# The down-projection of a conv-FFN as a seven-product block algorithm on three token groups

## The chip, the cores and the metric

One Trainium2 chip, one of its cores. The metric is device time in microseconds (us) of one execution of the whole kernel, which is one layer of a streaming encoder on 2048 prompt tokens and 64 sample tokens in float32.

## The reference, cut to what matters

```python
D_MODEL, D_FF, CONV_W = 1024, 2816, 3            # 2048 + 64 = 2112 tokens

def conv_ffn(x, buf, w_up, conv_w, conv_b, w_down):
    t = x.shape[1]
    u = x @ w_up                                  # (t, 2 * D_FF)
    ext = jnp.concatenate([buf.astype(u.dtype), u], axis=1)
    c = conv_b
    for k in range(CONV_W):
        c = c + ext[:, k:k + t] * conv_w[k]
    gate, val = jnp.split(c, 2, axis=-1)
    h = jax.nn.gelu(gate, approximate=True) * val
    return h @ w_down, ext[:, -(CONV_W - 1):]

# in the layer, after attention and its output projection (w_out):
f, conv_p = conv_ffn(rmsnorm(xp, g_ffn_pre), zero_buf, w_up, conv_w, conv_b, w_down)
xp = xp + rmsnorm(f, g_ffn_post)
```

The change is in `h @ w_down` and in what stands around it: a product of 1024 x 2816 weights with 2816 x 2112 activations, a norm over the 1024 outputs of each token, and the residual addition.

## The kernel before, in words

Activations lie transposed, features on the 128 partitions and tokens along the free axis. Every float32 matmul is done in three: an operand x is split into `hi` (x rounded to fp32r by ScalarE) and `lo` (x - hi, by VectorE), and TensorE adds hi*hi, hi*lo and lo*hi in PSUM. So each operand costs ScalarE one rounding and VectorE one subtraction, called its *remainder* below.

The program has, one after the other, the input projection, attention, the output projection (TensorE line L2471, five token blocks of 424 columns), the up-projection (L2533) and the down-projection (L2554). All engines run programs written out in order, and semaphores join them. SP issues all loads and stores of these parts on one queue, in program order; a `wait_ge` on any engine holds everything behind it.

The up-projection already is a seven-product block algorithm (Strassen's in Winograd's form). It runs in 44 *quads* of 7 products of 24 matmuls with 264 columns: quads 0 to 21 for the first token half, 22 to 43 for the second. `sums` (VectorE) forms the weight sums of each quad, `up_weights` rounds them (ScalarE) and takes the remainders (VectorE), and the `mix_...` functions add the products. At quad 22, the *turn*, new activations are loaded (`load_left`, `load_right`), summed (`x_sums`), rounded (`x_round`) and split (`x_low`). Weights of two pairs (quads 22 and 23, `BACK`) are kept in DRAM and fetched by `fetch_weights`. Quads store 2112 tokens of h in DRAM (`keep_h`). Late norm work (`late_first`, `late_square`, GpSimd's `add_square`) goes through quads 1 to 20.

The down-projection runs over 5 blocks of 424 tokens (the last has 416), 8 output tiles m of 128 features and 2 halves of the 2816 inputs (11 tiles of 128 each). One (m, half) is a chunk: 33 matmuls, a weight load of 704 KB (`load_down`, two buffers), one rounding on ScalarE (L2820) and one remainder on VectorE (L3098), each 128 x 1408. All of a block's h is split once, in 22 pieces (L2835, L3103), as the block before finishes with its buffers. After the second half of m ScalarE squares the tile (L2588) and copies it to `y` (L2843); GpSimd adds the squares (L2433). In the next block TensorE sums them over partitions (L2481), ScalarE takes the root (L2604), VectorE the reciprocal (L2891) and then eight pairs of a scaling (L3202) and a residual addition (L3205). After the last block the same stands at the end of the kernel (L3230, L3238).

```python
            for b in range(BLOCKS):
                for m in range(KD):
                    for half in range(2):
                        c = 2 * KD * b + 2 * m + half
                        if m == KD - 1 and b < LAST:
                            for k in range(half * HALF, (half + 1) * HALF):
                                h_low(b + 1, k)
                        if c + 2 < 2 * KD * BLOCKS:
                            down_weights(c + 2)
```

These lines are VectorE's order. Ahead of the up-projection, in the output projection's first block, SP loads the output weights (`load_out`), block 1's input (`load_a`) and x (`load_x`); in its last block ScalarE both evacuates output tiles (`out_tile`, L2588 and L2596) and prepares the first quad (`x_round`, `up_weights`).

Of the kernel before, what the change touches and what calls it, by code (L numbers as in the profile page):

```python
# [17 lines left out]
ALU = mybir.AluOpType  # L18
# [5 lines left out]
P = 128  # L24
# [1821 lines left out]
def mix_and_ffn(nc, d, mix, attend, old_sems):  # L1846
# [5 lines left out]
    with ExitStack() as ctx:  # L1852
# [3 lines left out]
        def sem(name):  # L1856
# [27 lines left out]
        H_LATER = (35608, 35608 + TB)  # L1884
        H_AT = [lo + TB * x for lo, a, z in ((25432, 0, 5), (31792, 0, 4), (0, 0, 4), (6336, 0, 14), (0, 4, 14), (31792, 4, 9))
                for x in range(a, z)]
        H_FREE = (1,) + (2,) * 4 + (4,) * 8 + (5,) * 4 + (6,) * 5
# [3 lines left out]
            [(16512, 3 * KH * P), (25856, 3 * KH * P)] + [(at, TB) for at in (*H_LATER, *H_AT)]  # L1891
# [75 lines left out]
        def operands_of(at):  # L1967
            return area[:, at:at + HALF * P].rearrange("p (k m) -> p k m", k=HALF)

        H_GROUPS = ((0, 5, 12272), (5, 10, 22456), (10, 12, 24576), (12, 13, 14392), (13, 15, 18048), (15, 22, 28824))  # L1970
        h_raw = [tiles_of(at, z - a, TB) for a, z, at in H_GROUPS]
        h_first = [rounded(room, TB * x, TB) for x in range(2)]
        h_later = [rounded(area, at, TB) for at in H_LATER]
        h_place = [rounded(area, at, TB) for at in H_AT]

        def h_hi(b, k):
            return (h_later if b else h_first)[0] if k == 0 else h_place[2 * k - 2]

        def h_lo(b, k):
            return (h_later if b else h_first)[1] if k == 0 else h_place[2 * k - 1]  # L1980

        wd_raw = [operands_of(at) for at in (16640, 15232)]
        y = [tiles_of(5632, KD, TB, rest), tiles_of(9024, KD, TB, rest)]
        x1d = tiles_of(0, KD, TB, room)

        def h_tile(k):
            g = next(g for g, (a, z, _) in enumerate(H_GROUPS) if a <= k < z)
            return h_raw[g][:, k - H_GROUPS[g][0]]

# [36 lines left out]
        h_in = [sem(f"mf_h_in{g}") for g in range(6)]  # L2026
        h_hi_made = sem("mf_h_hi_made")
        h_split = sem("mf_h_split")
        k_free = sem("mf_k_free")
        wd_in = [sem("mf_wd_in0"), sem("mf_wd_in1")]  # L2030
# [3 lines left out]
        y_out = [sem("mf_y_out0"), sem("mf_y_out1")]  # L2034
# [39 lines left out]
        def down_chunk(b, m, half):  # L2074
            return DC + 2 * KD * b + 2 * m + half

        sq_down = [tiles_of(2 * TB, 2, TB, room), tiles_of(19072, 2, TB)]
# [9 lines left out]
        for b in range(BLOCKS):  # L2087
            for j in range(KD):
                squares["down", b, j] = len(squares)

        def square_place(what):
            return (sq_down[min(what[1], 1)] if what[0] == "down" else sq)[:, squares[what] % 2]
# [36 lines left out]
        def _(sp):  # L2129
# [76 lines left out]
            def load_down(c):  # L2206
                m, half = c // 2 % KD, c % 2
                sp.dma_start(wd_raw[half], d["w_down"][2 * m + half]).then_inc(wd_in[half], 16)

            def load_h(b, g):  # L2210
                a, z, _ = H_GROUPS[g]
                col, n = cols(b)
                sp.dma_start(h_raw[g][:, :, 0:n], d["h_rows"][:, a:z, col:col + n]).then_inc(h_in[g], 16)
# [91 lines left out]
            for q in range(QUADS):  # L2305
                nxt, turn, last = q + 2 < QUADS, q == KF - 1, q == QUADS - 1
                if last:
                    sp.wait_ge(h_out, stores_of_h(KF))
                    load_down(0)
                for t in late_x1(q):  # L2310
                    late_first(t)
# [9 lines left out]
                if last:  # L2321
                    load_h(0, 0)
# [4 lines left out]
                if last:  # L2327
                    load_h(0, 1)
# [7 lines left out]
                if last:  # L2336
                    for g in range(2, 5):
                        load_h(0, g)
                    load_down(1)
# [3 lines left out]
                if last:  # L2343
                    load_h(0, 5)
# [29 lines left out]
            def load_x1(b):  # L2374
                col, n = cols(b)
                sp.wait_ge(y_made, KD * b) if b else sp.wait_ge(chunk_done, down_chunk(0, KD - 1, 0) + 1)
                sp.dma_start(x1d[:, :, 0:n], d["x1_scr"][:, :, col:col + n]).then_inc(x1_in, 16)

            def keep_y(b, part):
                col, n = cols(b)  # L2380
                of = slice(KH * part, KH * (part + 1))
                sp.wait_ge(y_made, KD * b + KH * (part + 1))
                sp.dma_start(d["y"][:, of, col:col + n], y[b % 2][:, of, 0:n]).then_inc(y_out[b % 2], 16)

            for b in range(BLOCKS):
                for m in range(KD):
                    for half in range(2):
                        c = 2 * KD * b + 2 * m + half
                        if c + 2 < 2 * KD * BLOCKS:
                            sp.wait_ge(w_split, UW_C + c + 1)  # L2390
                            load_down(c + 2)
                    if b == 0 and m == 4:
                        keep_h(QUADS - 1)
                        sp.dma_start(d["conv_p"], halo[:]).then_inc(conv_out, 16)
                        sp.dma_start(d["conv_s"], halo_s[:]).then_inc(conv_out, 16)
                    if b == 1 and m == 0:
                        sp.wait_ge(sq_added, squares["down", 0, KD - 1] + 1)
                        load_x1(0)
                        sp.wait_ge(h_out, stores_of_h(QUADS))
                    if b < LAST and m in (2, 3, 4):  # L2400
                        if m == 2:
                            sp.wait_ge(h_split, KF * (b + 1))
                        for g in range(2 * m - 4, 2 * m - 2):
                            load_h(b + 1, g)
                    if b and m in (3, 5):
                        keep_y(b - 1, (m - 3) // 2)
                    if b and m == 5:
                        load_x1(b)
# [1024 lines left out]
```

## Time and profile before

| | us |
|---|---|
| median of 3 runs (2635.35 to 2637.81) | 2635.36 |
| the profiled execution | 2632.94 |
| its span, first to last instruction | 2631.1 |
| TensorE busy | 2544.0 (97%) |
| VectorE busy | 1924.6 (73%) |
| ScalarE busy | 1289.3 (49%) |
| GpSimd busy | 474.5 (18%) |

The span is the time from the first to the last instruction of the profiled execution. Busy times are sums over the whole span; stages differ. In the down-projection, from 2109.00 to 2614.50, VectorE is busy for 249.23 of 505.50 us. In rows of the profile PE is TensorE, PEld its weight loads, DVE VectorE, ACT ScalarE, POOL GpSimd and SPq the queue that issues DMA.

### The profile page before, as it was taken

The numbers are of one execution on the slowest core, as the hardware profiler recorded it, in microseconds if no ns is written. First come the engines' busy times: TensorE is split into PE (matmuls) and PEld (weight loads), VectorE is DVE, ScalarE is ACT, GpSimd is POOL, SyncE is SP. The second block draws the span as 40 slices with busy tenths as digits, with TensorE's granted clock in tenths as the row PEclk, the third lists the DMA queues.
The fourth block names the chain that finished last, engine by engine and source line by source line (L and its number), as shares of the span: only waits on it lengthen the run. The fifth ranks groups of instructions, "written<-read, shape, count | busy, mean of one in ns | idle before, by whom it ended". The sixth has DMA issues, their size and how long they took to land. (4 is left out here: it accounts for less than half of the span.)

```text
span 2631.1 us, 42786 instructions
## 1 busy us (share of the span) xinstructions
PE 2544.0 (97%) x15721; PEld 2347.8 (89%) x15721; DVE 1924.6 (73%) x2629; ACT 1289.3 (49%) x2477; POOL 474.5 (18%) x367
## 2 busy tenths in 40 slices
PE   8999978899999999999999999999999999999997
PEld 7999955577777779999999999899999999999997
DVE  6877668787877864978888887988887755455454
ACT  5444258576767773454444443544444534334242
POOL 1111041243444434440010000000000011111111
PEclk9999989899999999999999999999999999999999
DMA  7666556544444424556443335322222454654633
GB/s 217 229 223 226 197 181 173 106 86 82 83 83 78 82 90 156 172 187 235 159 133 104 115 111 199 137 86 78 74 77 87 148 196 139 244 175 171 237 132 120
DMA packets 225556, 382.12 MB, mean 145 GB/s; under 512 B 57285, under 2 KB 162469, under 8 KB 223525
## 3 DMA queue, kind: packets, MB, share of 16 engines
q1 hardware_dynamic: 225348, 379.44, 46.6%
q8 instruction: 120, 1.97, 0.3%
q14 instruction: 88, 0.71, 0.1%
HBM read 272.84 MB, written 107.30 MB: 144 GB/s over the span
## 5 line engine op out<-in xcount | busy, mean ns | idle before, releaser
L2533 PE MATMUL mf_ps<-mf_rounded,mix_rest_rounded 128*128 128x264 f32 x4752 | 675.3, 285 | 0.8 <-DVE mf_area L3021 0.8
L2533 PEld LDWEIGHTS mf_ps<-mf_rounded,mix_rest_rounded 128*128 128x128 f32 x4752 | 618.8, 189 | 2.1 <-DVE mf_area L3021 1.0
L2554 PE MATMUL mf_ps<-mf_rounded,mix_rest_rounded 128*128 128x424 f32 (+1 forms) x2616 | 505.2, 354 | 0.7 <-DVE mf_rounded L3103 0.7
L2554 PEld LDWEIGHTS mf_ps<-mf_rounded,mix_rest_rounded 128*128 128x128 f32 x2616 | 491.0, 188 | 12.9 <-issue 1.3
L3098 DVE TENSOR_TENSOR mix_rest_rounded<-mf_area,mix_rest_rounded 128x1408 fp32r<-128x1408 f32 x80 | 129.8, 1623 | 245.4 <-ACT mix_rest_rounded L2820 245.4
L2533 PE MATMUL mf_ps<-mf_rounded,mf_rounded 128*128 128x264 f32 x1584 | 280.7, 286 | 11.2 <-DVE room_rounded L2973 6.4
L2820 ACT ACTIVATE mix_rest_rounded<-mf_area 128x1408 fp32r<-128x1408 f32 x80 | 110.5, 1381 | 306.9 <-PE mf_ps L2554 306.9
L1643 PE MATMUL at_ps<-ahead_q,ahead_k 96*128 96x512 f32 (+8 forms) x1008 | 258.7, 365 | 0.3 <-DMA ahead_q<-la_turned_top 0.3
L1700 ACT ACTIVATE la_prob<-at_ps 128x512 f32<-128x512 f32 (+1 forms) x336 | 175.5, 522 | 153.1 <-PE at_ps L1643 141.3
L2433 POOL TENSOR_TENSOR mf_area<-mf_area 128x424 f32<-128x424 f32 (+1 forms) x97 | 160.4, 1654 | 493.3 <-ACT mf_area L2588 374.7
L2533 PEld LDWEIGHTS mf_ps<-mf_rounded,mf_rounded 128*128 128x128 f32 x1584 | 228.7, 189 | 13.1 <-issue 6.6
L1743 DVE TENSOR_REDUCE la_part<-at_ps 128x1 f32<-128x512 f32 (+4 forms) x328 | 188.7, 594 | 60.2 <-PE at_ps L1629 57.9
L1643 PEld LDWEIGHTS at_ps<-ahead_q,ahead_k 96*128 96x128 f32 (+2 forms) x1008 | 180.3, 192 | 37.4 <-DMA ahead_q<-la_turned_top 0.4
L1441 DVE TENSOR_TENSOR la_low<-la_prob,la_high 128x512 fp32r<-128x512 f32 (+3 forms) x227 | 154.6, 688 | 34.3 <-ACT la_high L1701 30.7
L1701 ACT ACTIVATE la_high<-at_ps 128x512 fp32r<-128x512 f32 (+1 forms) x336 | 174.2, 518 | 0.0
L1441 POOL TENSOR_TENSOR la_low<-la_prob,la_high 128x512 fp32r<-128x512 f32 (+3 forms) x109 | 123.9, 1137 | 270.1 <-ACT la_high L1701 242.3
L778 PE MATMUL pi_acc<-pi_x_hi,pi_w_hi 128*128 128x424 f32 (+1 forms) x400 | 147.3, 368 | 11.1 <-DVE pi_x_lo L555 8.2
L778 PE MATMUL pi_acc<-pi_x_lo,pi_w_hi 128*128 128x424 f32 (+1 forms) x400 | 143.0, 357 | 0.0
L778 PE MATMUL pi_acc<-pi_x_hi,pi_w_lo 128*128 128x424 f32 (+1 forms) x400 | 142.7, 357 | 0.0
L3069 DVE SCALAR_TENSOR_TENSOR mf_area<-mf_area,mf_conv_w 128x1056 f32<-128x1056 f32 (+1 forms) x88 | 116.5, 1324 | 30.8 <-ACT mf_area L2743 30.7
L2430 POOL COPY mf_area<-room 128x424 f32<-128x424 f32 x1 | 1.5, 1519 | 720.2 <-ACT room L2588 720.2
L1629 PE MATMUL at_ps<-ahead_k,ahead_q 112*128 112x512 f32 (+4 forms) x328 | 120.4, 388 | 10.7 <-DVE la_part L1743 10.4
(249 smaller groups left out, 4610.1 us busy)
## 6 DMA issues: line engine op xcount, KB each, us to landing
mf_area<-in_w_down SPq DMA_DIRECT2D x80, 704.0 KB, 4.1
mix_rest<-in_w_up SPq DMA_DIRECT2D x168, 256.0 KB, 2.8
pi_w_raw<-in_w_in SPq DMA_DIRECT2D x49, 512.0 KB, 6.4
h_scr<-mf_area SPq DMA_DIRECT2D x22, 528.0 KB, 3.6
h_scr<-mf_area SPq DMA_DIRECT2D x22, 496.0 KB, 3.4
mf_area<-h_scr SPq DMA_DIRECT2D x8, 1060.0 KB, 6.8
la_rec_all<-inv_scr SPq DMA_DIRECT2D x32, 256.0 KB
ahead_k<-kn_scr SPq DMA_DIRECT2D x28, 280.0 KB, 5.0
```

The source lines that it names most:

```text
L778: mm = pe.matmul(acc[:, g, 0:n], w[:, s, k], x[:, par, k, 0:n], start=(k == 0 and m == 0), stop=(k == KD - 1 and m == 2))
L1441: eng.tensor_tensor(low[0:keys, x % RING, off:n], prob[0:keys, x % RAWS, off:n], high[0:keys, x % RING, off:n].bitcast(F32), ALU.subtract) ...
L1629: pe.matmul(sx[0:rows, (NCH * p + first_chunk[pos] + m) % 2, 0:n], q[0:MR, p, 0, q0:q0 + rows], k[0:MR, p, 0, c0:c0 + n], start=True, stop ...
L1643: mm = pe.matmul(out, k[0:rows, p, a, c0:c0 + keys], q[0:rows, p, b, n0 + off:n0 + n], start=(term == 0), stop=(term == 2))
L1700: act.activation(prob[0:keys, x % RAWS, off:n], sc[0:keys, x % 4, off:n], ACT.Exp, scale=MLA_SCALE)
L1701: act.activation(high[0:keys, x % RING, off:n], sc[0:keys, x % 4, off:n], ACT.Exp, scale=MLA_SCALE).then_inc(exp_done, 1)
L1743: dve.tensor_reduce(part[0:rows, parity(p, pos), t, slot:slot + 1], sx[0:rows, bank, 0:n], AX_X, ALU.max).then_inc(sx_free, 1)
L2433: pool.tensor_tensor(ss[kind][:, 0:n], tile[:, 0:n], ss[kind][:, 0:n], ALU.add).then_inc(sq_added, 1)
L2533: mm = pe.matmul(pair[slots[i]][:, e], w[:, k], x[:, e * HB:(e + 1) * HB], start=(k == 0 and m == 0 and i < 5), stop=(k == KH - 1 and m == 2),
L2554: mm = pe.matmul(acc[:, t % 2, 0:n], w[:, half, k], x(b, kk)[:, 0:n], start=(kk == 0 and e == 0), stop=(kk == KF - 1 and e == 2))
L3069: dve.scalar_tensor_tensor(out=cv[g][:, 0:n], in0=u[g][:, 1:1 + n], scalar=conv_w[:, 1, tile:tile + 1], in1=cv[g][:, 0:n], op0=ALU.mult, o ...
L3098: dve.tensor_tensor(w_lo[:, half], wd_raw[half], w_hi[:, half].bitcast(F32), ALU.subtract).then_inc(w_split, 1)
```

## The change

The down-projection becomes seven products of blocks: output features in two halves of 4 tiles, inputs in two halves of 11 tiles, and tokens in 3 groups (`DG`) of two sides of `DT` = 352 columns. With B11, B21 (side 0) and B12, B22 (side 1) as the input halves of h, the seven operands are, in order of the products 0 to 6: B11, B21, T2 = T3 + B11, T3 = B22 - B12, T4 = B21 - T2, T1 = B22 - T2, B22. The weights are, in the same order: A11, A12, S2, S3, A22, S1, S4, with S1 = A21 + A22, S2 = S1 - A11, S3 = A11 - A21, S4 = A12 - S2.

- A chunk is now (group g, product i, tile m): 84 chunks of 33 matmuls with 352 columns, 4 to a product.
- Products 0, 2, 3 and 4 (`Q_STEPS`) add up in PSUM bank m without a restart, and ScalarE copies the state after each; products 1, 5 and 6 (`ADDED`) go to bank 4 + m, VectorE adds them onto a copied corner (`corner_add`), and ScalarE squares the result.
- The four weight sums are made by GpSimd in quads 23 to 38, in 32 pieces of four 128 x 176 additions, each loaded from `w_down` and stored to a new DRAM buffer `sums_scr`; products 2, 3, 5 and 6 load their weights from there.
- The operands are loaded whole (11 x 352 columns, 1.98 MB) into five buffers that change roles from group to group; VectorE makes the four sums of a group (`b_sum`, 3872 columns each); each operand is rounded (`b_round`) and split (`b_low_of`) in three parts of 3, 4 and 4 tiles during the product before.
- Six reorderings: `load_x(0)` after the output weights 6 and 7; `keep_xn` before `load_left`; the second part of `fetch_weights(BACK[0])` from the end of quad 20 to product 4 of quad 21, behind `load_left` of T4; `up_weights(0, .)` on ScalarE one output tile later; `x_round(1, B11)` and `tap(q, 1)` ahead of the late norm work; the last quad's `corner_out` and `tap` ahead of the down-projection's loop.

```diff
@@ SP @@
-            load_x(0)
             for c in range(6, KD):
                 load_out(c)
+            load_x(0)
...
+            keep_xn(LAST - 2, 1)
             load_left(0, B11, 0, 0)
-            keep_xn(LAST - 2, 1)
...
+                if 0 <= pieces < PAIRS_OF_PIECES:
+                    load_pieces(2 * pieces)
+                    load_pieces(2 * pieces + 1)
...
                 sp.wait_ge(chunk_done, product(q, 3))
-                if last:
-                    load_h(0, 5)
+                if 0 <= pieces < PAIRS_OF_PIECES:
+                    keep_pieces(2 * pieces)
+                    keep_pieces(2 * pieces + 1)
                 sp.wait_ge(chunk_done, product(q, 4))
                 if nxt:
                     load_weights(q + 2, A22)
                 if turn:
                     load_left(1, T4, 3, 1)
+                    fetch_weights(BACK[0], 1)
...
+                if last:
+                    load_b(0, "e")
+                    load_b(0, "b")
                 sp.wait_ge(chunk_done, product(q, 6))
+                if last:
+                    load_b(0, "c")
...
-                if q + 2 == BACK[0]:
-                    fetch_weights(q + 2, 1)
...
+            for c in range(CHUNKS):
+                g, i, m = of_chunk(c)
+                sp.wait_ge(chunk_done, done(c))
+                if c + 4 == 2 * KH:
+                    for x in range(2):
+                        sp.wait_ge(pieces_out[x], 64 * (PIECES // 2))
+                if c + 4 < CHUNKS:
+                    load_down(c + 4)
+                if c == 0:
+                    load_b(0, "d")
...
+                if m == KH - 1:
+                    to, name = ((g, "a again"), (g, "e again"), (g + 1, "a"), (g + 1, "e"), (g + 1, "b"), (g + 1, "c"), (g + 1, "d"))[i]
...
+                    if to < DG:
+                        load_b(to, name)
+                if i == 4 and m == 0:
+                    if g:
+                        keep_y(g - 1, 1)
+                    load_x1(g, 0)
+                if i == 6 and m == 2:
+                    keep_y(g, 0)
+                    load_x1(g, 1)
@@ GpSimd @@
+            for it in range(PIECES):
+                a11, a12, a21, a22 = sum_homes[it % 2]
+                pool.wait_ge(pieces_in[it % 2], 64 * (it // 2 + 1))
+                pool.tensor_tensor(a22, a21, a22, ALU.add).then_inc(pieces_made, 1)
+                pool.tensor_tensor(a21, a11, a21, ALU.subtract).then_inc(pieces_made, 1)
+                pool.wait_ge(pieces_made, 4 * it + 2)
+                pool.tensor_tensor(a11, a22, a11, ALU.subtract).then_inc(pieces_made, 1)
+                pool.wait_ge(pieces_made, 4 * it + 3)
+                pool.tensor_tensor(a12, a12, a11, ALU.subtract).then_inc(pieces_made, 1)
@@ TensorE @@
                 for k in range(HALF):
+                    for p, (a, _) in enumerate(PARTS):
+                        if m == 0 and k == a:
+                            pe.wait_ge(b_split, len(PARTS) * n + p + 1)
+                    w, x = slice(P * k, P * (k + 1)), slice(DT * k, DT * (k + 1))
+                    for e, (l, r) in enumerate(((hi, x_hi_), (hi, x_lo_), (lo, x_hi_))):
+                        mm = pe.matmul(out, l[:, w], r[:, x], start=(k == 0 and e == 0 and i in (0, 1, 5)),
+                                       stop=(k == HALF - 1 and e == 2), skip_group_check=True)
@@ ScalarE @@
+            corner_out(QUADS - 1)
+            tap(QUADS - 1, 1)
+            tap(QUADS - 1, 0)
+            for c in range(CHUNKS):
+                g, i, m = of_chunk(c)
+                n = DS * g + i
+                if c:
+                    down_out(c - 1)
+                if c + 2 < CHUNKS:
+                    down_weights(c + 2)
+                if m < len(PARTS) and n + 1 < DG * DS:
+                    b_round(n + 1, m)
...
@@ VectorE @@
+            for c in range(CHUNKS):
+                g, i, m = of_chunk(c)
+                n = DS * g + i
+                if c and (c - 1) // KH % DS in ADDED:
+                    corner_add(c - 1)
+                if c + 2 < CHUNKS:
+                    down_weights(c + 2)
+                if c in (8, 9):
+                    conv(QUADS - 1, 9 - c)
+                if c == 11:
+                    glu(QUADS - 1)
+                if m and n + 1 < DG * DS and (n + 1) % DS != 2:
+                    b_low_of(n + 1, m - 1)
+                if g == 0 and (i, m) in ((0, 3), (1, 0), (1, 1)):
+                    b_sum(0, {(0, 3): T3_NO, (1, 0): T2_NO, (1, 1): T1_NO}[i, m])
+                if g and i == 0 and m in (2, 3):
+                    b_sum(g, T2_NO if m == 2 else T1_NO)
+                if i == 1 and m == 2:
+                    b_sum(g, T4_NO)
+                if i == 1 and m == KH - 1:
+                    for p in range(len(PARTS)):
+                        b_low_of(n + 1, p)
+                if i == 6 and m == 2 and g + 1 < DG:
+                    b_sum(g + 1, T3_NO)
+                if i == 5 and m == 2:
+                    down_invert(NORMS + 2 * g)
+                if (i, m) in ((5, 2), (5, 3), (6, 0), (6, 1)):
+                    j = 2 * ((5, 2), (5, 3), (6, 0), (6, 1)).index((i, m))
+                    scaled(g, 0, j)
+                    scaled(g, 0, j + 1)
+                    residual_added(g, 0, j)
+                    residual_added(g, 0, j + 1)
...
```

`down_out(c)` (ScalarE) waits for chunk c, and for its `corner_add` where the product is 1, 5 or 6. `down_weights(c + 2)` on ScalarE waits for chunk c - 1 and for its load; on VectorE it waits for ScalarE's rounding.

## Rows read from the trace of the kernel before

**Rows 1.** The chain of waits, in order of time: start, length, what.
```profile
1629.88 8.61 DMA mf_area<-xn_scr
...
1651.89 450.13 PE mf_ps L2533 x3672
...
2521.00 93.46 PE mf_ps L2554 x495
```
**Rows 2.** Windows, first of line L2554, then of L2533: length, TensorE's busy time (matmuls).
```profile
2216.00:2300.00 84.00, 84.00 (x438) 81.99 (x437) 1.00 0.65 229
2525.00:2605.00 80.00, 80.00 (x425) 79.33 (x425) 1.00 0.43 148
...
1700.00:2000.00 300.00, 300.00 (x2466) 299.99 (x2465) 1.00 0.24 80
```
**Rows 3.** What TensorE waited for: us in total, times, longest.
```profile
PE mf_ps L2533 <- DVE room_rounded L2973: 6.4, 1, 6.4
...
PE mf_ps L2471 <- DVE mf_rounded L2880: 3.5, 1, 3.5
PE mf_ps L2471 <- ACT mf_area L2596: 3.2, 1, 3.2
```
**Rows 4.** Groups in the down-projection, shapes apart: count, busy us, mean ns.
```profile
L2554 PEld LDWEIGHTS mf_ps<-mf_rounded,mix_rest_rounded 128*128 128x128 f32 x2586 | 485.4, 188 | 12.7 <-issue 1.3 <-DVE mix_rest_rounded L3098 1.0
...
L2820 ACT ACTIVATE mix_rest_rounded<-mf_area 128x1408 fp32r<-128x1408 f32 x78 | 107.7, 1381 | 306.9 <-PE mf_ps L2554 306.9
L3202 DVE SCALAR_TENSOR_TENSOR mix_rest<-mix_rest,mf_gains,mf_area 128x424 f32<-128x424 f32 x32 | 34.4, 1075 | 0.0
L2843 ACT ACTIVATE mix_rest<-mf_ps 128x424 f32<-128x424 f32 x32 | 16.5, 517 | 0.0
L2891 DVE RECIPROCAL mf_area<-mf_area 128x424 f32<-128x424 f32 x4 | 11.2, 2797 | 0.3 <-ACT mf_area L2604 0.3
```
**Rows 5.** The same in the second half of the up-projection: a long addition, one from PSUM.
```profile
L3034 DVE TENSOR_TENSOR mf_area<-mf_ps,mf_area 128x264 f32<-128x264 f32 x22 | 9.3, 422 | 0.0
...
L2966 DVE TENSOR_TENSOR mf_area<-room,mf_area 128x2112 f32<-128x2112 f32 x1 | 2.4, 2358 | 0.1
```
**Rows 6.** Timeline of the second block: start, length, engine, line.
```profile
2228.22 0.65 DVE L3202 SCALAR_TENSOR_TENSOR mix_rest<-mix_rest,mf_gains,mf_area 128x424 f32<-128x424 f32 x1
...
2233.03 1.62 DVE L3098 TENSOR_TENSOR mix_rest_rounded<-mf_area,mix_rest_rounded 128x1408 fp32r<-128x1408 f32 x1 [3.53 <-ACT mix_rest_rounded L2820]
...
2233.49 2.13 POOL L2433 TENSOR_TENSOR mf_area<-mf_area 128x424 f32<-128x424 f32 x1 [11.06 <-ACT mf_area L2588]
2234.58 1.50 DVE L3202 SCALAR_TENSOR_TENSOR mix_rest<-mix_rest,mf_gains,mf_area 128x424 f32<-128x424 f32 x1
```
**Rows 7.** The DMA queue of the page, a window at the turn (GB/s last), a load.
```profile
q1 hardware_dynamic: 225348, 379.44, 46.6%
...
1630.00:1632.00 2.00, 2.00 (x19) 2.00 (x18) 0.63 (x2) 0.00 (x0) 0.00 (x0) 1.00 1.04 405
...
mf_area<-in_w_down SPq DMA_DIRECT2D x16, 704.0 KB, 4.1
```
**Rows 8.** Windows after two waits: five busy times, granted clock, DMA share, GB/s.
```profile
1010.00:1012.00 2.00, 1.69 (x5) 1.61 (x6) 1.96 (x3) 2.00 (x5) 1.21 (x1) 0.50 0.00 0
...
1016.00:1018.00 2.00, 2.00 (x11) 1.93 (x11) 0.25 (x1) 0.05 (x1) 0.00 (x0) 0.93 0.00 0
...
1656.00:1658.00 2.00, 2.00 (x11) 2.00 (x11) 2.00 (x5) 2.00 (x5) 0.00 (x0) 0.51 0.46 182
```
**Rows 9.** A window of the late up-projection, VectorE alone: length, busy, clock, DMA.
```profile
1880.00:2000.00 120.00, 95.01 (x129) 1.00 0.25 81
```
**Rows 10.** Line L2433 on GpSimd: shortest, median and longest ns, first and last start.
```profile
L2433 POOL TENSOR_TENSOR mf_area<-mf_area x97: 1083/1489/4141, 989.5 to 2604.0; 128x424 f32<-128x424 f32 x77, 128x416 f32<-128x416 f32 x20
```
**Rows 11.** GpSimd's groups, shapes apart: two short additions.
```profile
L1441 POOL TENSOR_TENSOR la_low<-la_prob,la_high 128x256 fp32r<-128x256 f32 x7 | 6.0, 851 | 4.9 <-ACT la_high L1701 4.9
...
L1441 POOL TENSOR_TENSOR la_low<-la_prob,la_high 128x64 fp32r<-128x64 f32 x7 | 2.2, 320 | 15.5 <-ACT la_high L1701 15.5
```

More of the change, by code:

```diff
@@ L2086, in mix_and_ffn @@
             squares["res", c, j] = len(squares)
-        for b in range(BLOCKS):
-            for j in range(KD):
-                squares["down", b, j] = len(squares)
+        for g in range(DG):
+            for i in (1, 4, 5, 6):
+                for m in range(KH):
+                    squares["down", g, i, m] = len(squares)
         def square_place(what):
-            return (sq_down[min(what[1], 1)] if what[0] == "down" else sq)[:, squares[what] % 2]
+            return (sq_down if what[0] == "down" else sq)[:, squares[what] % 2]
         NORMS = 2 * BLOCKS
@@ L2447, in _, with down_square @@
                 add_square(("res", c, j), 0, late_y[t % 2], cols(c)[1], j == 0)
-            for b in range(BLOCKS):
-                for j in range(KD):
-                    if j == 0:
-                        pool.wait_ge(summed, NORMS + b)
-                    if b == LAST and j == KD - 1:
-                        break
-                    add_square(("down", b, j), 0, square_place(("down", b, j)), cols(b)[1], j == 0)
+            for it in range(PIECES):
[7 more added lines that the diff above has]
+                pool.tensor_tensor(a12, a12, a11, ALU.subtract).then_inc(pieces_made, 1)
+            def down_square(g, i, m):
+                side = 0 if i in (1, 4) else 1
+                first = i in (1, 5) and m == 0
+                if first and g:
+                    pool.wait_ge(summed, NORMS + 2 * (g - 1) + side + 1)
+                what = ("down", g, i, m)
+                n, ss_, tile = squares[what], ss_down[side], square_place(what)
+                pool.wait_ge(sq_made, n + 1)
+                if first:
+                    pool.tensor_copy(ss_, tile).then_inc(sq_added, 1)
+                else:
+                    pool.wait_ge(sq_added, n)
+                    pool.tensor_tensor(ss_, tile, ss_, ALU.add).then_inc(sq_added, 1)
+            for g in range(DG):
+                for i in (1, 4, 5, 6):
+                    for m in range(KH):
+                        if g < DG - 1 or i < 6 or m < KH - 1:
+                            down_square(g, i, m)
         @block.tensor
@@ new lines, in down_norm @@
+            def down_norm(g, side):
+                pe.wait_ge(sq_added, squares["down", g, 6 if side else 4, KH - 1] + 1)
+                pe.wait_ge(rms_made, NORMS + 2 * g + side)
+                if side:
+                    pe.wait_ge(corner_added, added_at(g, 6, KH - 1))
+                else:
+                    pe.wait_ge(chain_kept, kept_at(g, 4, KH - 1))
+                pe.matmul(ps[:, 7 if side else 3, 0:DT], ones[:], ss_down[side], start=True, stop=True,
+                          skip_group_check=True).then_inc(summed, 1)
@@ L2568, in _ @@
+            for c in range(CHUNKS):
+                down(c)
+                g, i, m = of_chunk(c)
+                if g and i == 0 and m == 1:
+                    down_norm(g - 1, 1)
+                if i == 5 and m == 1:
+                    down_norm(g, 0)
+            last = squares["down", DG - 1, 6, KH - 1]
             pe.wait_ge(sq_added, last)
-            pe.wait_ge(rms_made, NORMS + LAST)
-            pe.matmul(st[:, 0:n], ones[:], ss[0][:, 0:n], start=True, stop=False)
+            pe.wait_ge(rms_made, NORMS + 2 * DG - 1)
@@ L2803, in _ @@
                     x_round(0, B22)
+                if q == KF - 1:
+                    x_round(1, B11)
+                if q < KF:
+                    tap(q, 1)
                 if q in LATE_NORM:
```

483 lines of the change are left out of this document (269 added, 214 removed).

## The prediction

> **What bounds the kernel now.** The chain of waits comes first. The reader is to see that from the end of the turn between the two token halves to the last matmul it is TensorE almost without a break: 3672 matmuls of the up-projection, which end at 1651.89 + 450.13 = 2102.0, then the down-projection, five blocks, of which the last stands in the rows [rows 1]. It ends at 2521.00 + 93.46 = 2614.5. So the down-projection is 512.4 us long, and 16.6 of the span's 2631.1 lie behind it. The windows on two lines give TensorE's pace where nothing interrupts it: 300.00 / 2465 = 121.7 ns for a 264-column matmul, 84.00 / 436.5 (438 less those cut by the window's edges) = 192.4 ns for 424 columns, 80.00 / 424 = 188.7 ns for 416 [rows 2]. TensorE's own waits are few: three of 3.5, 3.2 and 6.4 us are the ones that the reorderings can touch [rows 3].
>
> **Matmuls.** Before: 4 x 528 x 192.4 ns + 528 x 188.7 ns = 506.0 us. After: 3 groups x 7 products x 4 output tiles x 11 x 3 = 2772 matmuls of 352 columns, no row of which exists. A line through 264 and 424 columns gives 160.6 ns; the nearest rows per column give 159.7 (424) and 162.3 (264). 2772 x 160.6 = 445.2 us, so **-60.8** (-63 to -56). A chunk, 33 matmuls, is then 5.30 us. The 6.4 us of the stage that aren't matmuls (its entry, the norm's matmuls) I leave as they are.
>
> **What VectorE must do in 5.30 us.** This is where I expect the gain to go. Prices at the new sizes: a weight remainder of 1408 is recorded at 1.62, and the next instruction begins 0.07 before that record ends [rows 6]: 1.55. An operand remainder (1056 + 1408 + 1408) is 1.17 + 1.55 + 1.55. A sum of 3872 elements, by the line through 1408 and 2112 elements [rows 5, 6], is 4.1. A corner addition from PSUM, 0.42 at 264 columns [rows 5], is 0.51 at 352. A reciprocal (2.8 at 424) is 2.3. A scaling and its residual addition come to 0.92 (0.65 for the scaling when undisturbed [rows 6], times 352 / 424, and an addition alike). ScalarE: weight rounding 1.38, a copy or square 0.45 at 352 for 0.52 at 424 [rows 4].
>
> After a chunk of products 1, 5 and 6 the work is a relay: corner addition 0.51 (VectorE), square 0.45, rounding 1.38 (both ScalarE, in order behind the addition), remainder 1.55 (VectorE): 4.0 with hand-overs, in which VectorE does 2.06 of work; it begins, by my estimate, 0.25 after the chunk's start. After the other chunks the remainder ends 3.7 after the chunk's start. What stands behind it in VectorE's order goes on top, and all of it is late if one is.
>
> Groups 1 and 2, from chunk 0,2 (product, tile): 3.7 + 1.55 + 4.1 (T2) = 9.35, 4.05 late. 0,3: 4.05 + 1.55 + 1.55 + 4.1 (T1), 5.95 late. 1,0: 2.2 late. 1,1: 0.9 late. 1,2: 0.9 + 4.0 + 4.1 (T4), 3.7 late. 1,3: 3.7 + 4.0 + 1.17 = 8.9: only then is the first part of product 2's operand split, and TensorE wanted it at 5.3. Wait **3.7**, twice = 7.4.
>
> Products 5 and 6, each group: 5,2 ends at 4.25 + 1.55 + 2.3 + 1.84 = 9.9 (reciprocal, two tiles finished), 5,3 at 6.7 into 6,0; its operand part is ready 4.9 into 6,0, wanted at 3.4: wait 1.6. From there each chunk takes 6.9 or more of VectorE; with the next group's T3 behind 6,2, the last third of the next product 0 is split 34.9 us after 6,0 began, and wanted at 27.2, with 0.9 lost before on a weight: 8.6 more. Sum 3 x 1.6 + 2 x 8.6 = **22.0**.
>
> Group 0: loads of 1.98 MB for e and b are issued some 2.9 us before the last up-projection product ends, c at its end, d with the weight chunk 4 after chunk 0, weight chunk 5 after chunk 1: 9.4 MB ahead of chunk 5's landing. The highest rate in the rows is 405 GB/s, the mean while busy is 379.44 MB / (0.466 x 2631 us) = 309 [rows 7]; at some 350 it lands at 25 us, where TensorE would reach its third part of product 1 at 24.6 and VectorE must first split weight 5 and that part: wait 5. Then T3, T2, T1 and T4 stand in four successive chunks with the relay between, and product 2's operand comes 14 late. At 309 GB/s 24 in all; with loads at no cost still 10.6. I take **20**. Behind the waiting remainder of weight 5 on VectorE stand these four sums and, through ScalarE's rounding of T2, its corner squares.
>
> Together 49.4 of waits; bounds 25 (half of each, if the lateness is made up sooner than I walk it) and 65.
>
> **TensorE's clock after a wait.** A wait of 3.5 us, over at 1010.3, was followed by a granted clock of 0.50, which is the 1.2 GHz level, until about 1016, and the 6.4 us wait, over at 1651.9, by the same until about 1657.5 [rows 1, 8]: 5.7 us at half speed, 2.8 lost each. Three waits above 7 us: 8.4; two of 3.7 at some 1.8: **+12** (0 to 16).
>
> **The reorderings.** (1) load_x(0), 1.74 MB, no longer stands before the output weights 6 and 7: at 405 GB/s they land 4.3 earlier, more than the 3.5 wait on L2880, and the slow clock behind it goes: -6.4. (2) The store before load_left, and up_weights one tile later: the 3.2 wait on L2596 is ScalarE sitting in up_weights(0, 0) while the evacuation is queued behind; it goes, with its clock, and x_sums starts up to 2.7 earlier (the 1.08 MB load that the store no longer stands behind, at 405 GB/s): -4 (0 to -5). (3) In the turn the chain hangs on an xn_scr load for 8.61 us [rows 1]; fetch_weights(BACK[0], 1), 2.1 MB or 5.2 us at 405 GB/s, moves from ahead of it on SP's queue to behind load_left of T4, and lands well before product 3 of that quad. VectorE is free about 4 earlier; with the clock -5 (0 to -9). The tap and x_round ahead of late_square, and the last quad's taps ahead of the down-projection's loop (some 4 us of ScalarE while TensorE has chunks 0 and 1 ready), change only the order of work that ends before it is wanted. Sum **-15** (-6 to -20).
>
> **GpSimd's weight sums.** 32 pieces x 4 additions of 176 columns in 16 quads, 8 a quad. Their 1.44 MB of DMA a quad is 71 GB/s where the row shows a DMA share of 0.25 [rows 9]; SP waits for them before load_weights(q + 2, A22), which has two quads of lead. What can cost is VectorE: the timeline shows a 424-column addition on GpSimd, 1.08 at its shortest [rows 10], recorded at 2.13 because it began during a remainder, and a scaling behind it taking 1.50 for 0.65 [rows 6]. A quad is 168 x 121.7 ns = 20.4 us, VectorE's share of it 95.01 / 120 = 16.2 [rows 9]. A 176-column addition lies between 0.32 (64 columns) and 0.85 (256) [rows 11]. Half of 8 x 0.6 put on VectorE makes 18.6: hidden. **+1** for single collisions (0 to 41, below). The 47 squares of 352 columns start while VectorE waits in the relay: 0; without that cover 0.42 each, which is what the scalings now pay on average (1.075 [rows 4] for 0.65), 20.
> The Trainium skill, "SBUF — State Buffer", section Who interferes with whom, says that VectorE with two SBUF inputs and GpSimd reading SBUF take one port pair in turn, each for a whole instruction; this case's trace agrees (1.50 for 0.65). By it every sum may hold VectorE up for its whole length, which is rival (b).
>
> **Behind the last matmul**: 352 instead of 416 columns in 17 instructions, one corner addition more: **-1**.
>
> **Sum.** -60.8 + 49.4 + 12 - 15 + 1 - 1 = -14.4. The profiled execution took 2632.94, 2.4 under the median: 2618.5 there, **2621** against the median of 2635.36.
>
> **Rivals.** (a) The waits are half of what I walk (a sum starts earlier than its place suggests because VectorE runs ahead between gates): 25 less, and 6 less for the clock, 2590. For it: VectorE has only some 115 us of work in a group's 148. Against: it works in order. (b) Slower: the sums hold VectorE up for all of their length. Place: quads 23 to 38. 8 x 0.85 = 6.8 makes 23.0 a quad, 2.6 over, 16 times: +41, 2662. It begins to cost at 0.53 us a sum and ends my gain at 0.64. Against: VectorE waits for TensorE in each quad, and additions from PSUM have one SBUF input. (c) Slower: loads. A group asks for 28 x 0.72 + 7 x 1.98 + 5.8 = 39.9 MB in 148 us, 269 GB/s; a chunk's weights are asked for one chunk before ScalarE wants them, 5.8 us, and land in 4.1 now [rows 7]. At 309 GB/s each operand load pushes a weight chunk some 2 us late, in 21 products about 30 us, 2650. (d) The 188 ns of a weight load [rows 4] bound the pace: 2772 x 188 = 521, +76, 2697. Against: at 264 columns loads follow each other every 121.7 ns. That the products save no matmul time at all would need 506.0 / 2772 = 182.6 ns a matmul, and is part of (d).
>
> **How the numbers follow.** Forecast 2621 (2603 to 2640) 0.52; (a) 0.24; (b) 0.09; (c) 0.10; (d) 0.05. 0.2% is 5.3 us, about what a measurement here can tell. Faster: 0.42 of the forecast and all of (a), 0.66. Same: 0.06 of the forecast and 0.01 of (c), 0.07. Slower: 0.27. The range leaves out (d), the far ends of (a), (b) and (c): 2588 to 2652.
>
> **What would show it.** After: about 2770 matmuls at 159 to 163 ns where undisturbed; TensorE waiting for operand remainders on VectorE at the start of product 2 (long in group 0) and at products 6 and 0; a clock of 0.5 behind these; no wait on L2880 in the output projection; quads 23 to 38 still 20.4 us long. Wrong if the quads grow, if TensorE waits for weight remainders in most chunks, or if it hardly waits.

## The result, and the profile after

The changed kernel takes 2627.27 us (median of 7 runs, 2623.02 to 2630.95) against 2635.35 beside it: a ratio of 0.9973 with an interval of 0.9963 to 0.9983. That is a gain of 8.1 us by the medians and of 7.1 (4.5 to 9.8) by the ratio, where 14.4 were forecast. Sign and range hold, the size does not. The profiled executions stand 9.0 apart (2623.97 against 2632.94), their spans 9.4.

First what TensorE waited for in the down-projection (columns as in [rows 3]):

```profile
PE mf_ps L2679 <- DVE mf_rounded L3252: 26.1, 8, 7.4
PE mf_ps L2679 <- DVE mix_rest_rounded L3252: 19.7, 3, 11.5
PE mf_ps L2679 <- DVE mix_rest_rounded L3243: 1.1, 2, 0.6
```

L3252 is an operand remainder, L3243 a weight remainder. Two of the waits, from TensorE's timeline, stand in group 0, at the third part of product 1's operand and at product 2:

```profile
2123.87 0.95 PE L2679 MATMUL mf_ps<-mf_rounded,mf_rounded 128*128 128x352 f32 x2 [5.82 <-DVE mf_rounded L3252]
2155.39 0.63 PE L2679 MATMUL mf_ps<-mf_rounded,mf_rounded 128*128 128x352 f32 x1 [11.49 <-DVE mix_rest_rounded L3252]
```

The windows of the whole stage, before and after (length, TensorE's matmuls, its weight loads, VectorE, ScalarE, GpSimd, granted clock, DMA share, GB/s):

```profile
2102.00:2614.50 512.50, 510.69 (x2650) 496.66 (x2649) 256.18 (x260) 189.91 (x271) 88.22 (x39) 1.00 0.52 180
```
```profile
2093.20:2606.20 513.00, 466.19 (x2786) 461.24 (x2785) 342.00 (x281) 225.38 (x250) 44.85 (x47) 0.95 0.63 219
...
2340.00:2380.00 40.00, 40.00 (x250) 40.00 (x249) 24.10 (x24) 19.85 (x23) 1.89 (x2) 1.00 0.71 250
```

The stage is as long as before, 513.0 for 512.5. The last window, with no wait in it, has 250 matmuls in 40.00 us, 160 ns each (the prediction's line through [rows 2] gave 160.6): the matmuls did get cheaper, and all of it went into waits and a clock of 0.95. The gain was made elsewhere: the up-projection's first matmul stands at 1168.2 for 1179.8, its end at 2093.2 for 2102.0, and behind the last matmul 15.4 us are left for 16.6.

The waits of the output and up-projection up to the turn, where [rows 3] had three:

```profile
PE mf_ps L2639 <- DVE room_rounded L3119: 5.9, 2, 5.6
PE mf_ps L2639 <- DVE mf_area L3167: 3.2, 2, 3.0
```

The 3.5 and the 3.2 are gone and the 6.4 is 5.6, but a new wait of 3.0 stands in quad 0. Gone as well are eight waits of the kernel before that the prediction did not count among those that the reorderings can touch:

```profile
PE mf_ps L2533 <- DVE mf_area L3062: 4.8, 8, 1.5
```

### The profile page after: what moved, and what is told of

Its sections match the earlier page's. It is cut to its first block and busy times, and to the rows that moved or that the text cites. A ratio compares the mean times of both kernels' runs of the same rounds, so it can differ in the third digit from the quotient of the medians.

```text
span 2621.7 us, 43576 instructions
## 1 busy us (share of the span) xinstructions
PE 2497.4 (95%) x15855; PEld 2310.2 (88%) x15855; DVE 2045.3 (78%) x2651; ACT 1320.7 (50%) x2451; POOL 590.4 (23%) x503
## 5 line engine op out<-in xcount | busy, mean ns | idle before, releaser
L2639 PEld LDWEIGHTS mf_ps<-mf_rounded,mix_rest_rounded 128*128 128x128 f32 x4752 | 622.3, 190 | 6.9 <-DVE mf_area L3167 5.9
L2679 PE MATMUL mf_ps<-mf_rounded,mf_rounded 128*128 128x352 f32 x1914 | 427.2, 330 | 46.8 <-DVE mf_rounded L3252 26.1
L2679 PEld LDWEIGHTS mf_ps<-mf_rounded,mf_rounded 128*128 128x128 f32 x1914 | 333.7, 193 | 51.7 <-DVE mf_rounded L3252 21.5
L2639 PEld LDWEIGHTS mf_ps<-mf_rounded,mf_rounded 128*128 128x128 f32 x1584 | 228.2, 189 | 7.4 <-issue 5.8
L2517 POOL TENSOR_TENSOR mf_area<-mf_area 128x424 f32<-128x424 f32 (+1 forms) x70 | 103.5, 1478 | 186.3 <-ACT mf_area L2893 104.9
L2535 POOL TENSOR_TENSOR mf_area<-mf_area 128x176 f32<-128x176 f32 x32 | 40.5, 1266 | 439.4 <-DMA mf_area<-in_w_down 439.4
L3215 DVE SCALAR_TENSOR_TENSOR mf_area<-mf_area,mf_conv_w 128x1056 f32<-128x1056 f32 (+1 forms) x88 | 124.4, 1414 | 18.5 <-ACT mf_area L2874 18.3
L3218 DVE SCALAR_TENSOR_TENSOR mf_area<-mf_area,mf_conv_w 128x1056 f32<-128x1056 f32 (+1 forms) x88 | 127.2, 1445 | 3.1
L2679 PE MATMUL mf_ps<-mix_rest_rounded,mf_rounded 128*128 128x352 f32 x396 | 129.5, 327 | 0.0
```

The costliest lines, as they stand in the source:

```text
L2517: pool.tensor_tensor(ss[kind][:, 0:n], tile[:, 0:n], ss[kind][:, 0:n], ALU.add).then_inc(sq_added, 1)
L2639: mm = pe.matmul(pair[slots[i]][:, e], w[:, k], x[:, e * HB:(e + 1) * HB], start=(k == 0 and m == 0 and i < 5), stop=(k == KH - 1 and m == 2),
L2679: mm = pe.matmul(out, l[:, w], r[:, x], start=(k == 0 and e == 0 and i in (0, 1, 5)), stop=(k == HALF - 1 and e == 2), skip_group_check=True)
L3215: dve.scalar_tensor_tensor(out=cv[g][:, 0:n], in0=u[g][:, 1:1 + n], scalar=conv_w[:, 1, tile:tile + 1], in1=cv[g][:, 0:n], op0=ALU.mult, o ...
L3218: dve.scalar_tensor_tensor(out=cv[g][:, 0:n], in0=u[g][:, 0:n], scalar=conv_w[:, 0, tile:tile + 1], in1=cv[g][:, 0:n], op0=ALU.mult, op1=A ...
```

## Experiments

**The reorderings alone, and the products alone.** Five of the six reorderings put into the kernel before, and the same five undone in the changed one, for example:

```diff
-            load_x(0)
             for c in range(6, KD):
                 load_out(c)
+            load_x(0)
```

> The kernel before with five of the six reorderings and its own down-projection. Theory A (the net gain is the reorderings', the products themselves give nothing): the up-projection ends about 13.7 us earlier, as the changed kernel was at the end of its turn, and nothing is lost in the second half, where no weight pieces are moved: some 2622 us against 2635.4, no slower than the changed kernel. Rival B (the gain is the products'): within 5 us of the kernel before.

> The changed kernel with the same five reorderings undone: the products, the weight sums and the last quad's taps are left. Theory A: down-projection +0.7, tail -1.2, and the 4.9 us lost around quad 26: +4.4, so 2640 (2636 to 2644), not faster than before. Rival B: 2627, as the changed kernel.

Measured: the reorderings alone 2622.3 us, ratio 0.9954 (0.994 to 0.9967), 11.9 gained; the products alone 2638.88, ratio 1.002 (1.0011 to 1.0029), 4.7 lost. Theory A holds on both sides: by itself the part that the change is named for makes the kernel slower. The profiled executions show where. A stage is counted here from its first matmul on TensorE to the first of the next, the down-projection to its last, in us:

| stage | before | changed | reorderings alone |
|---|---|---|---|
| ahead of the up-projection | 1179.76 | 1168.19 | 1168.29 |
| quads 0 and 1 | 43.73 | 49.46 | 49.55 |
| quads 2 to 21 | 418.82 | 412.63 | 413.03 |
| quads 22 to 24, the turn | 70.85 | 69.64 | 70.55 |
| quads 25 to 27 | 61.45 | 66.15 | 61.45 |
| quads 28 to 43 | 327.26 | 327.25 | 327.26 |
| down-projection | 512.61 | 512.92 | 512.63 |
| behind it | 16.63 | 15.48 | 16.62 |

The reorderings gain ahead of the up-projection and in quads 2 to 21, and lose in quads 0 and 1. The weight sums, which the reorderings alone don't have, lose in quads 25 to 27.

**VectorE's order in the down-projection.** The same instructions, each weight remainder moved behind the rest of its chunk:

```diff
-                if c + 2 < CHUNKS:
-                    down_weights(c + 2)
                 if m and n + 1 < DG * DS and (n + 1) % DS != 2:
                     b_low_of(n + 1, m - 1)
...
+                if c + 2 < CHUNKS:
+                    down_weights(c + 2)
```

> The changed kernel with VectorE's order in the down-projection alone changed: in each chunk the sums, scalings and operand remainders, whose inputs are ready, go ahead of the weight remainder, which hangs on the relay through ScalarE but is wanted only a chunk later; the reciprocal, the four scaled pairs and the next group's T3 go one chunk later. No instruction more or less. Theory A (the lateness is the order, VectorE standing idle in the relay ahead of long sums): a sum costs a chunk 0.51 + 4.1 + 1.55 = 6.2 in place of 8.1; the walk leaves about 1 us at group 0's product 2, nearly nothing in groups 1 and 2, and the 5.8 of group 0's loads: the 47 us of waits fall to 7 to 15 and the slow clock behind them mostly goes, 2575 to 2595. Rival C (VectorE has too much work, or the loads are late): waits stay above 30 and the time above 2608.

Measured: 2575.2 us, ratio 0.9778 (0.9765 to 0.9791), 52 below the changed kernel. The cause shows on VectorE's timeline of the changed kernel, group 0, product 1:

```profile
2133.47 0.52 DVE L3283 TENSOR_TENSOR room<-mf_ps,room 128x352 f32<-128x352 f32 x1
2136.37 1.63 DVE L3243 TENSOR_TENSOR mf_rounded<-mf_area,mf_rounded 128x1408 fp32r<-128x1408 f32 x1 [2.38 <-ACT mf_rounded L2954]
2137.91 4.19 DVE L3271 TENSOR_TENSOR mf_area<-mf_area,mix_rest 128x3872 f32<-128x3872 f32 x1
2142.01 0.52 DVE L3283 TENSOR_TENSOR room<-mf_ps,room 128x352 f32<-128x352 f32 x1
2144.42 1.63 DVE L3243 TENSOR_TENSOR mix_rest_rounded<-mix_rest,mf_rounded 128x1408 fp32r<-128x1408 f32 x1 [1.89 <-ACT mf_rounded L2954]
```

After a corner addition (L3283) VectorE stands 2.4 us for ScalarE's rounding, although the sum behind it (L3271, 4.19) has its inputs, the last of which was done at 2133.55. From corner addition to corner addition it takes 8.54 where a chunk has 5.3. In the new order the sum fills that gap:

```profile
2132.30 0.52 DVE L3283 TENSOR_TENSOR room<-mf_ps,room 128x352 f32<-128x352 f32 x1
2132.74 4.18 DVE L3271 TENSOR_TENSOR mf_area<-mf_area,mix_rest 128x3872 f32<-128x3872 f32 x1
2136.84 1.90 DVE L3243 TENSOR_TENSOR mf_rounded<-mf_area,mf_rounded 128x1408 fp32r<-128x1408 f32 x1
2138.66 0.51 DVE L3283 TENSOR_TENSOR room<-mf_ps,room 128x352 f32<-128x352 f32 x1
```

That is 6.36 us a chunk. The window of the whole stage, columns as above:

```profile
2097.70:2557.40 459.70, 450.99 (x2786) 447.63 (x2785) 352.49 (x281) 225.24 (x250) 82.61 (x47) 1.00 0.70 245
```

The stage is 459.7 long at a clock of 1.00, with VectorE busier than before the edit (352 for 342). Rival C, too much work or loads too late, falls.

**Where the weight sums cost.** In the changed kernel TensorE waits 2.1 and 0.6 us in quad 25, and the clock is 0.66 from 1715 to 1720; neither the kernel before nor the reorderings alone have that. Four runs, of which the first moves SyncE's stores of the sums, the second has this edit:

```diff
-        FIRST_PIECES = KF + 1
+        FIRST_PIECES = KF + 3
```

> The changed kernel with SyncE's stores of the weight sums put behind the store of h and the A22 load of each of the quads 23 to 38 instead of ahead of them. Theory D (the 4.9 us lost around quad 26 are SyncE's queue: keep_h waits behind the pieces' stores, the next tap waits for the store): most of it comes back, the up-projection ends some 4 us earlier, 2623. Rival E (GpSimd's sums hold VectorE): the wait on mix_first at about 1714 stays, 2627.

> The changed kernel with the weight sums in quads 25 to 40 in place of 23 to 38, nothing else. The run before this one left the order of quad 24, where the loss lies, as it was: its store of h was still issued behind the sums' stores, at 1707.15 against 1695.57 in the kernel before. Theory D (SyncE's queue in quads 23 and 24, where the store of h comes last in the quad): TensorE's waits at about 1713 to 1722 (2.7 us) and the slow clock behind them are gone, as in the run of the reorderings alone, -4.4: 2623 (2620 to 2625). Rival E (GpSimd's additions hold VectorE in any quad that has them): the wait moves two quads later and the time stays 2627.

> The changed kernel with all its additions on GpSimd in the same quads, but no wait and no DMA of the pieces on SyncE ahead of a quad's A22 load or store of h: a pair is loaded behind the A21 load and stored behind the next quad's A11 load. Theory D (SyncE's queue: the A22 load behind the pieces' stores arrives 1.5 to 1.8 us after VectorE wants it in quads 24 and 25, the stores of h 2.5 late): VectorE no longer waits there and the 2.7 us of waits of TensorE at 1713 to 1722 go: 2623. Rival E (VectorE's own instructions are slower while GpSimd adds: 1.5 to 1.6 us for 1.3 in quads 23 and 24, which have no slack): the waits stay, 2627.

> The changed kernel with the 128 additions on GpSimd left out; the pieces are loaded and stored as before, so that four of the seven products work on weights that aren't summed. Theory D (the queue): 16 DMAs of the pieces a quad still stand ahead, though SyncE no longer waits for GpSimd; most of the loss stays, 2625 to 2627. Rival E (GpSimd slows VectorE): VectorE's convolutions are 1.31 again, the waits at 1713 to 1722 go and the time is 2622 to 2623.

Measured: 2626.95, 2622.75, 2623.74 and 2621.44 (ratios to the kernel before 0.9967, 0.9963, 0.9963 and 0.9956, each within 0.0015; the changed kernel has 0.9973). The times alone hardly tell the four apart; the traces do: quads 25 to 27 take 66.01, 63.02, 63.33 and 61.59 us, where the kernel before has 61.45 and the changed one 66.15 (65.36 to 67.73 in the other runs with these sums as they are). The two store times in the second expectation aren't of the same store, the two traces lying some 9 us apart there; against the run with the sums two quads later, the changed kernel's store of h in quad 24 is 2.5 late (1704.14 for 1701.60). The changed kernel shows both candidates, first on VectorE's timeline, then on SyncE's queue:

```profile
1674.15 1.62 DVE L3215 SCALAR_TENSOR_TENSOR mf_area<-mf_area,mf_conv_w 128x1058 f32<-128x1058 f32 x1
...
1685.54 0.69 DVE L3074 TENSOR_TENSOR mix_rest<-mix_rest 128x512 f32<-128x512 f32 x1 [1.46 <-issue]
```
```profile
1674.72 6.98 SPq L2286 DMA_DIRECT2D sums_scr<-mf_area  x8
1681.80 2.32 SPq L2233 DMA_DIRECT2D mix_rest<-in_w_up  x2
```

SyncE spends 6.98 us on eight stores, waiting for GpSimd between them; the A22 load behind them is issued at 1681.80, and quad 24's `sums` (L3074), one quad ahead, stand 1.46 for it: it lands at 1685.46. And a convolution (L3215) takes 1.62 while GpSimd adds. With SyncE's part gone (sums stored a quad later) and the convolutions of quad 23 still at 1.50 to 1.62, and then with the additions left out, the waits from 1700 to 1760 are:

```profile
PE mf_ps L2639 <- DVE mf_area L3191: 1.7, 1, 1.7
```
```profile
core 0 of [0], span 2618.8 us
engine line waited for: us in total, times, longest us
```

1.7, and none (the view is empty); in the last run every convolution of quads 23 and 24 is at 1.31 to 1.32. It still loads and stores all pieces, so their bytes are not the cause. So neither theory alone: GpSimd's additions are the root, and they act twice, by SyncE's wait for them (4.7 us lost in quads 25 to 27 become 1.9 without it, the clock behind the 1.7 staying at 1.00) and by slower VectorE instructions (the 1.9 become 0.1). The first run took away only the late A22 load: VectorE stands for it no more, but the store of h stayed 1.6 late and TensorE's waits stayed, 3.3 for 2.9. VectorE's busy time from 1662 to 1990 is 283.31 with the additions and 265.06 without: 18.25 / 128 = 0.14 us for each. That is no fixed price: in the third run, which loads the pieces later in the quad, the same window has 268.39, 0.03 for each. From quad 28 on all of it is hidden, 327.25 us in each of these kernels.

**Quad 0.** VectorE's first mixing addition put ahead of T4's remainders and quad 1's sums:

> The changed kernel with VectorE's order in quad 0 alone changed: the first mixing addition goes ahead of the four operand remainders of T4 and the sums of quad 1's weights, behind which it stood. Theory F: TensorE's wait of 3.0 us in quad 0 and the clock of 0.5 behind it (2.8) go: 2621.5 (2620 to 2624). Rival: the T4 remainder or quad 1's weight remainders, each 0.7 us later, become the wait and the time stays within 1.5 us of 2627.

Measured: 2629.86, not faster: Theory F falls. The wait changed its place. From 1170 to 1200, and then from 1200 to 1640, where the 3.6 is the wait of quad 1's first product:

```profile
PE mf_ps L2639 <- DVE mf_rounded L3119: 1.5, 1, 1.5
PE mf_ps L2596 <- DVE mf_area L3178: 1.4, 1, 1.4
...
PE mf_ps L2639 <- ACT mf_area L2743: 4.1, 2, 3.6
```

VectorE is busy 30.48 of the 32 us from 1168 to 1200, and what goes last (here the tap, with the late norm's root L2743 behind it) is waited for. Quads 0 and 1 take 51.25 us, 1.8 more than in the changed kernel. This order does not help alone; with the root ahead of the tap again, as in the run of everything together below, they take 46.82, 2.6 less than in the changed kernel.

**Single reorderings.** Each put alone into the kernel before:

> The kernel before with the three reorderings around the output projection alone (load_x(0) behind the output weights 6 and 7, the store ahead of load_left, the weight rounding one tile later). My prediction put them at 6.4 + 4 = 10.4 us; the changed kernel's trace has the up-projection begin 11.6 earlier, of which 5.3 are lost again in quad 0 behind VectorE's operand remainders. Theory of the traces: -6, so 2628 to 2630 against 2634. As predicted: -10.4, 2623 to 2625.

> The kernel before with one reordering alone: in quads 0 to 21 ScalarE's rounding of the next operand and the tap ahead of the late norm's root and the late squares. My prediction put it at nothing, as an order of work that ends before it is wanted. The traces: the eight waits of TensorE on VectorE's fourth mixing addition, 4.8 us in all, are gone in the changed kernel: -4.8, so 2629 to 2630. As predicted: within 2 us of the kernel before.

> The kernel before with one reordering alone: the second fetch of kept weights moved behind the load of T4 in the turn. My prediction put it at -5 (the operand load that VectorE waits for lands 4 earlier). The traces: issue to landing of that load went only from 8.7 to 6.8 us in one and to 8.4 in another, the wait of TensorE at the turn from 6.4 to 5.6 and to 6.4: -1 (0 to -2.5), 2632 to 2634. As predicted: 2629.

Measured: 2626.91, 2634.66 and 2632.62 against 2633.89; 7.0 gained (0.9971, 0.996 to 0.9982), nothing (0.9999, 0.999 to 1.0008), and 1.3, no more than the measurement can tell (0.9995, 0.9986 to 1.0004). The tap run does lose the eight waits on the fourth mixing addition, 4.8 us, but shows a new one: quad 1's first product waits for the late norm's root, which the tap now precedes.

```profile
PE mf_ps L2533 <- ACT mf_area L2611: 4.0, 2, 3.6
```

The three sum to 8.3, the five together gave 11.9. With intervals of about 3 us each the times don't settle the difference, but the stages of the traces say what each does. The output projection's three alone bring the up-projection forward by 8.7 and lose 4.7 in quads 0 and 1. The tap order alone makes quads 2 to 21 shorter by 5.4 and quads 0 and 1 longer by 3.2; its trace also begins the up-projection 4.7 later than the kernel before, in a part that the edit does not touch. Together the two lose 5.8 in quads 0 and 1 and not 7.9, as the wait for the root is 1.1 and not 3.6, and they keep 5.8 in quads 2 to 21. The fetch alone takes 0.8 off the turn, and 0.3 in the run of all five.

**Towards a faster kernel.** Group 0's loads, everything together, and the turn's two loads exchanged:

```diff
-                if turn:
-                    load_right(1, T2, 2, 1)
...
                 if turn:
                     load_right(1, T3, 1, 0)
+                    load_right(1, T2, 2, 1)
```

> The kernel with VectorE's new order in the down-projection, and in group 0 the load of d behind the weights of chunk 5 in place of ahead of them, T3 one chunk earlier. Of its 7.9 us of waits in the down-projection 6.6 are group 0's: 2.3 for weight 5, 0.8 for weight 7, 3.5 for product 2's operand. Theory G (weight 5 is late by the load ahead of it, the others by the sums that wait for it): about 2 are left, 2571 (2568 to 2573) against 2575.2. Rival (group 0 is bound by the bytes, so d only comes late in turn): 2574 or more.

> Together: VectorE's new order, group 0's loads, the sums two quads later, quad 0's order, and the late norm's root ahead of the tap again in the quads that have both (it gates the next quad's first product, 1.6 to 2.7 us of wait as it stands). If the parts add up: 2571 - 4.4 - 5.8 - 2 = 2559 (2555 to 2565). Rival: they share their slack, 2566 or more.

> The kernel with everything together and one more change: in the turn the load of T3, on which VectorE's first operand sum hangs, goes ahead of the load of T2, which is wanted some 5 us later, so that the two no longer share the queue. Theory H (T3's 6.8 us from issue to landing is T2's 1.08 MB ahead of it): it lands after some 4 us, the sum begins when product T1 is done, the wait of 6.4 us at the turn falls by 2 to 3 and the time to 2564 (2562 to 2566) from 2567.4. Rival: T2, now later, becomes what the chain waits for, and the time stays within 1 us or grows.

Measured: 2574.81 (0.9779, 0.9766 to 0.9792), 2567.39 (0.9751, 0.9737 to 0.9764) and 2560.67 us (0.9729, 0.9716 to 0.9742). Group 0's loads gave nothing that can be told from the order alone: the wait for weight 5 went, that of 2.9 us for product 2's operand stayed, so Theory G holds for its first wait only. The parts did not add up to 2559: by stage, against the run with group 0's loads, quads 0 and 1 gave 2.8 of the 7.8 expected there, and quads 25 to 27 2.3 of 4.4. The last run's mechanism holds: T3 lands 5.6 us after issue for 7.9 in the run before it (the theory's 6.8 is the changed kernel's, and it expected some 4) and the turn's wait is 4.4 for 6.4. Quads 22 to 24 are 2.1 shorter. Of the 7.8 between the two profiled executions 4.6 lie ahead of the up-projection, where the two kernels are the same, so the traces give the edit itself some 2 of the 6.7 us between the medians; the two ratios' intervals meet. The load on SyncE's queue and the sum that waits for it on VectorE:

```profile
1615.21 0.36 SPq L2222 DMA_DIRECT2D mf_area<-xn_scr  x1
```
```profile
1620.82 2.36 DVE L3100 TENSOR_TENSOR mf_area<-mf_area 128x2112 f32<-128x2112 f32 x1 [2.03 <-DMA mf_area<-xn_scr]
```

It is the fastest of all kernels run, 67 us below the changed one.

## Why the prediction had the direction, and which of its steps failed

**Matmuls**, -60.8: met. TensorE's busy time at a full clock fell from 510.69 to 450.99, -59.7; that is the order run, where the clock was 1.00.

**Waits in the down-projection**, +49.4: 46.9, or 45.0 more than the 1.9 that the stage had before. The walk along VectorE's order gives most places: 5 and 14 in group 0 were 5.8 and 11.5, the next product 0's 8.6 was 7.4 twice, product 2's 3.7 (its own sum, 8.9 - 5.3, gives 3.6) was 3.6 and 2.7. Product 6's 1.6 was 0.8 in each group, and the waits of 2.7 and 2.2 in groups 1 and 2 for the last part of product 5's operand are not in the walk. The prices held (a sum 4.18 for 4.1, a reciprocal 2.35 for 2.3).

**Clock**, +12: 466.19 - 450.99 = 15.2. The three together, +0.6, were the stage's +0.5, in part because the misses of the three cancel (+1.1, -4.4, +3.2). Rivals (a), (c) and (d) fall with it.

**The reorderings**, -15, is the first mis-sized term: 11.9 for five of them, and even that is near by luck, as three steps failed and partly cancel. The output projection's share came as put ahead of the up-projection (-11.6 at its first matmul for -10.4), but quads 0 and 1, where VectorE has hardly any idle time, gave 5.7 of it back (3.2 of waits more, the rest slow clock): I followed the gain to the start of the next stage, not to the engine that bounds that stage's start. The turn's -5 was 0.3 in the run of all five, 1.2 in the changed kernel: the fetch ahead of the operand load was not what made it late. Without it the load took 6.8 us of its 8.6 [rows 1] in the changed kernel and up to 9.1 in others. The tap and `x_round` order, put at nothing as "the order of work that ends before it is wanted", was wanted: its order took away the eight waits on L3062 and made quads 2 to 21 shorter, by 5.4 alone and 5.8 with all five. Alone it gained nothing that can be told, as the root's wait came in their place. In the trace of all five the parts are -11.5 + 5.8 - 5.8 - 0.3 = -11.8.

**The weight sums**, +1, is the second, and here a step of the working was wrong: "SP waits for them before load_weights(q + 2, A22), which has two quads of lead." The A22 weights of quad q + 2 are summed early in quad q + 1, in the kernel before some 6.5 to 9 us after that load is issued, and the store of h stands in the same queue. Nor is VectorE's share of a quad the 16.2 us of late quads everywhere: in the kernel before quad 23, the first with sums, has 18.36 of 20.50. The cost was 4.7, all of it in quads 25 to 27. Rival (b) did not come: by 0.14 us on VectorE for each addition, where it needed 0.53. The Trainium skill, "SBUF — State Buffer", section Who interferes with whom, has the two engines take turns at the shared port, and says that issue order decides which one blocks. The trace agrees that both pay: the convolution 1.62 for 1.31, and the same 47 instructions on GpSimd 82.61 us in the order run for 44.85. An addition, 0.55 us at its shortest, does not cost VectorE its whole length on average: 0.14, or 0.03 in the third run's order.

By the sum of the runs: -59.7 + 45.0 + 15.2 - 11.9 + 4.7 - 1.2 at the end = -7.9, beside the 8.1 measured.

## What to carry to other kernels

When an algorithm with fewer products moves work from TensorE to VectorE, walk that engine's written order chunk by chunk: a total that fits (342 of 513 us) says nothing, and an instruction that hangs on a relay through another engine belongs behind those whose inputs are ready. Follow a gain through to the next engine that is full, and a wait on a DMA queue through to when the transfers behind it are first read. Before putting a reordering at nothing, look for waits on what it moves, small ones too: eight of 0.6 us on average gave more here than the turn's one of 6.4. A change bundled with reorderings should be run both ways: here they made the gain and it made a loss, until its order was mended.

## What was not expected of the hardware

The slow clock cost a third of what the waits did: 15.2 us behind 46.9. Eight short stores that each wait for an engine held SyncE's queue for 7 us. The profiled executions differ by 3 to 5 us ahead of the up-projection, whose first matmul stood between 1166.8 and 1172 in the runs with the output projection's reorderings: times of one trace are best compared by stage.
